# A hybrid attention step on eight cores: the first weight blocks and the norms' weights are issued from ScalarE's DMA queue

**Profile.** How to read it: one execution, slowest core, us unless ns; L and a number is a source line. 1 busy time by engine, 2 the same in 40 slices (tenths; PEclk the granted TensorE clock), 3 DMA queues, 4 the chain that set the end, 5 groups by cost and what they waited for, 6 DMA issues and landing times.

```text
span 230.6 us, 3826 instructions; the slowest of 8 cores (227.7 to 230.6 us)
## 1 busy us (share of the span) xinstructions
PE 216.6 (94%) x1572; PEld 201.4 (87%) x1572; DVE 112.5 (49%) x204; ACT 78.7 (34%) x149; POOL 59.5 (26%) x48
## 2 busy tenths in 40 slices
PE   7299999999999999999999999999999979996993
PEld 2299998999899989969899889989998869996993
DVE  0268895996483050642020569556502561249431
ACT  4379866206061040545130075104322611020310
POOL 2327410849062009347040017000000000410400
PEclk9979999999999999999999999999999999997999
DMA  5998995794798200206002390636904835970421
GB/s 109 228 366 205 297 268 195 231 293 143 217 283 204 82 1 0 94 0 207 3 0 91 102 257 9 198 89 193 259 23 155 234 133 146 304 278 6 141 92 51
DMA packets 14577, 35.65 MB, mean 155 GB/s; under 512 B 2768, under 2 KB 6736, under 8 KB 14432
## 3 DMA queue, kind: packets, MB, share of 16 engines
q1 hardware_dynamic: 14560, 35.41, 51.4%
HBM read 34.08 MB, written 1.44 MB: 154 GB/s over the span
## 4 chain that ended last, share of the span: by engine, by line
PE 85%; DMA 7%; DVE 4%; SPq 1%; ACT 1%; issue 1%; DVEq 0%
PE wide L509 15%; PE wide L510 14%; PE wide L511 14%; PE wide L535 7%; PE wide L765 6%; PE bank L535 5%; PE wide L788 5%; DMA tail<-xT 5%; PE wide L592 3%; DMA x_first<-xT 3%; PE wide L777 3%; PE bank L613 2%; PE bank L604 2%; PE wide L740 1%; PE bank L571 1%; PE bank L644 1%
## 5 line engine op out<-in xcount | busy, mean ns | idle before, releaser
L509 PE MATMUL wide<-x_hi,w_hi 128*128 128x384 f32 (+1 forms) x208 | 69.0, 332 | 5.4 <-DVE x_lo L1191 3.4
L510 PE MATMUL wide<-x_lo,w_hi 128*128 128x384 f32 (+1 forms) x208 | 66.9, 322 | 0.0
L511 PE MATMUL wide<-x_hi,w_lo 128*128 128x384 f32 (+1 forms) x208 | 66.9, 322 | 0.0
L509 PEld LDWEIGHTS wide<-x_hi,w_hi 128*128 128x128 f32 x208 | 39.7, 191 | 7.6 <-issue 5.9
L510 PEld LDWEIGHTS wide<-x_lo,w_hi 128*128 128x128 f32 x208 | 39.6, 190 | 0.0
L511 PEld LDWEIGHTS wide<-x_hi,w_lo 128*128 128x128 f32 x208 | 39.5, 190 | 0.0
L1118 POOL TENSOR_TENSOR w_lo<-w_raw,w_hi 128x1024 fp32r<-128x1024 f32 x8 | 19.2, 2406 | 34.6 <-ACT w_hi L897 34.4
L1181 POOL TENSOR_TENSOR tail<-tail 128x288 f32<-128x288 f32 x4 | 3.1, 794 | 60.4 <-ACT tail L980 60.4
L535 PEld LDWEIGHTS bank<-x_gained,w_raw 128*128 128x128 f32 x128 | 16.3, 190 | 2.3 <-issue 1.5
L535 PE MATMUL bank<-x_gained,w_raw 128*128 128x144 f32 x128 | 17.4, 289 | 0.3 <-ACT v_tok L919 0.3
L765 PE MATMUL wide<-z,w_raw 128*128 128x144 f32 x128 | 16.2, 287 | 1.0 <-DVE z L1450 1.0
(11 more groups left out here) (204 smaller groups left out, 310.3 us busy)
## 6 DMA issues: line engine op xcount, KB each, us to landing
w_raw<-w_in SPq DMA_DIRECT2D x24, 512.0 KB, 6.4
w_raw<-w_out SPq DMA_DIRECT2D x8, 512.0 KB, 8.1
w_raw<-w_gate SPq DMA_DIRECT2D x8, 512.0 KB, 5.5
w_raw<-kb_cache SPq DMA_DIRECT2D x4, 512.0 KB, 6.2
w_raw<-vb_cache SPq DMA_DIRECT2D x4, 512.0 KB, 7.8
x_first<-xT SPq DMA_DIRECT2D x3, 520.0 KB, 7.3
early<-xT SPq DMA_DIRECT2D x2, 520.0 KB, 12.0
tail<-w_ple SPq DMA_DIRECT2D x1, 1024.0 KB, 6.0
```

The source lines that it names most:

```text
L509: pe.matmul(out, hi, x_hi[:, k, columns], start=start, stop=False)
L510: pe.matmul(out, hi, x_lo[:, k, columns], start=False, stop=False)
L511: return pe.matmul(out, lo, x_hi[:, k, columns], start=False, stop=stop)
```

**Timings so far.**

| what | before |
|---|---|
| time, median of 3 (lowest to highest) | 231.69 us (231.27 to 231.73) |
| the profiled execution: its own time; span of its slowest core | 232.44 us; 230.6 us |
| TensorE busy | 216.6 us (94%) |
| ScalarE busy | 78.7 us (34%) |
| transfers of the issuing queue | 35.41 MB, 51.4% of 16 engines |

**Computes.**

```python
h = rms_norm(x, pre_norm_g)
qa, ka, va, za, qb, kb, vb, zb = split(h @ w_in)
oa = sliding_window_attention(qa, ka, va, sinks)      # ALiBi, learned sinks
ob = differential_attention(qb, kb, vb, lam)          # two softmax maps a head, per-head RMS norm
mix = concat([oa * silu(za), ob * silu(zb)]) @ w_out
h = x + rms_norm(mix, post_g)
y = h + sigmoid(h @ w_gate) * rms_norm(p @ w_ple, ple_g)
```

**Modification.** The five transfers of k0, v0 and the gains are issued by ScalarE's instruction stream, ahead of its first table load and activation, in the order k0 first parts, gains, v0 first parts, k0 rest, v0 rest. SyncE issues x slices 0 to 5 without them, then everything else as before. Sizes, buffers and semaphores are the same.

```diff
-            load_part("k0", slice(0, HEAD), head_in["k0"])
-            sp.dma_start(gain[:], gains).then_inc(gain_in, 16)
             sp.dma_start(x_raw[0][:, 0:NEAR], xT[:, 0, 0:NEAR]).then_inc(near_in, 16)
-            load_part("v0", slice(0, HEAD), head_in["v0"])
             sp.dma_start(x_raw[0][:, FAR], xT[:, 0, FAR]).then_inc(x_in[0], 16)
             load_x(1)
-            load_part("k0", slice(HEAD, KT), block_in[slot_of("k0")])
             load_x(2)
-            load_part("v0", slice(HEAD, KT), block_in[slot_of("v0")])
             for k in range(3, NX):
                 load_x(k)
...
+            def load_part(b, part, sem):
+                source = w_in[W_IN.index(b)].rearrange("p (k c) -> p k c", k=KT)
+                act.dma_start(block(b)[:, part, :], source[:, part, :]).then_inc(sem, 16)
+
+            for b in ("k0", "v0"):
+                load_part(b, slice(0, HEAD), head_in[b])
+                if b == "k0":
+                    act.dma_start(gain[:], gains).then_inc(gain_in, 16)
+            for b in ("k0", "v0"):
+                load_part(b, slice(HEAD, KT), block_in[slot_of(b)])
             act.wait_ge(warm_clear, 1)
             fetch_table(0, ACT.Copy)
             head_high("k0")
```

More of the change, by code:

```diff
@@ L439, in load_x @@
                 sp.dma_start(x_raw[k % NX], xT[:, k, :]).then_inc(x_in[k % NX], 16)
-            def load_part(b, part, sem):
-                sp.dma_start(block(b)[:, part, :], sources[b].rearrange("p (k c) -> p k c", k=KT)[:, part, :]).then_inc(sem, 16)
-            load_part("k0", slice(0, HEAD), head_in["k0"])
-            sp.dma_start(gain[:], gains).then_inc(gain_in, 16)
             sp.dma_start(x_raw[0][:, 0:NEAR], xT[:, 0, 0:NEAR]).then_inc(near_in, 16)
-            load_part("v0", slice(0, HEAD), head_in["v0"])
             sp.dma_start(x_raw[0][:, FAR], xT[:, 0, FAR]).then_inc(x_in[0], 16)
             load_x(1)
-            load_part("k0", slice(HEAD, KT), block_in[slot_of("k0")])
             load_x(2)
-            load_part("v0", slice(HEAD, KT), block_in[slot_of("v0")])
             for k in range(3, NX):
```

**Predicted.** TensorE's waits for inputs in the first 15 us were taken to bound the change's effect; overlapping delays of x slices 0 and 1 gave 231.7 + 1.3 = 233.0 us, between 230.2 and 234.8.

**Effect.** Slower: a run takes 1.2% more time than it did.

| what | before | after |
|---|---|---|
| time, median (lowest to highest) | 231.71 us (231.27 to 232.06) | 234.59 us (233.04 to 236.04), four executions each |
| ratio to before | | 1.0119, 95% interval 1.0077 to 1.0161 |
| the profiled execution: its own time; span of its slowest core | 232.44; 230.6 us | 233.04; 231.2 us |
| first far matmul of slice 0, mean of the eight cores of the profiled execution | 10.55 us | 12.57 us |
| end of the head (first matmul of the norm's sums), mean of the eight cores | 34.50 us | 36.50 us |

The kernel is 1.2% slower. The profiled execution of after is the fastest of its four, so its span shows only 0.6 us of the 2.9 us between the medians.

What follows compares the result with a forecast made beforehand.

Steps and rivals of the forecast that it cites:

- The path to the end: TensorE waits for inputs in the first 15 us, then is busy nine tenths of nearly every slice; head losses reach the end.
- Issues count for little: At the start, four issues off the x queue's way gain little: DMA engines are already 0.91 busy from 6 to 8 us.
- even sharing by bytes: At the start, two queues share engines evenly: x slice 0 completes after about 1040 KB, not 788; slice 1 2080, not 1308.
- my sum: Whole kernel: 231.7 + 1.3 = 233.0 us, the delays of x slices 0 and 1 overlapping.
- a delay of x that did not come: In the head, slice 0 about 1.2 us later, slice 1 about 3 us later, landing near 13.7 instead of 10.67.
- The loss that I described: At the start, the rest of the weights competes with x: 250 KB more cost slice 0 about 1.2 us.
- ScalarE's issues are hidden: At the start, ScalarE issues five transfers ahead of its first work, which its waits for x hide.
- The strongest way to the other side: At the start, a second queue fills latency, slice 0 lands some 2 us earlier; 229.5 us; faster by over 0.2%: chance 0.31.
- its first half: At the start, the engines' low rate is latency that a second queue fills; x slice 0 lands some 2 us earlier.

Runs made afterwards that it cites:

- the first experiments: The kernel before, unchanged, run again on the chip of the first four follow-up runs: 232.22 us over 14 executions.

**Why the prediction was right and where it was wrong.**

**The main cause.** The kernel became 1.2% slower (ratio 1.0119, interval 1.0077 to 1.0161) because the small transfers that open the head came late on ScalarE's queue. The 16 DMA engines take turns between the two queues by count of packets (one row each) and not by bytes: 30 and 30 packets between 5 and 6 us, with 0.09 MB on the x queue and 0.01 MB on the other, and 658 and 666 packets from 2 to 13 us. So a small transfer on ScalarE's queue lands just behind the large one at the same place in the x queue. On the profiled core the gains (the norm's weights, rows of 100 bytes) landed at 8.0 us instead of 3.9, behind the last 768 columns of x slice 0, its far part, with rows of 3,072 bytes, at 7.8. The first parts of v0 landed at 10.3 instead of 5.7, behind slice 1 at 10.1. TensorE's first matmul on the far part then came at 12.57 us instead of 10.55, and the head ended 2.0 us later, both as the mean of eight cores. Moving only these small transfers, and no rest of a block, gave the same waits and a ratio of 1.0105 (1.0069 to 1.0141), the whole loss within its interval.

**The path to the end: right.** I said that TensorE waits for inputs in the first 15 us and hardly afterwards, so what the head loses reaches the end. The 2.0 us at the first far matmul are 2.0 us at the head's end. The profiled execution shows only 1.0 us of it at the end, in the mean of the eight spans (230.4 us against 229.4), for two reasons. On the slowest core TensorE had waited 0.67 us for a load near the end before and no longer does. And six cores of the execution of before fell to a lower clock once more, between 208 and 216 us (0.68 from 208 to 212 us on that core), against two of after. Behind the head, the cores that fell took 195.3 us and the others 193.7 before, 194.9 and 193.5 after: such a fall costs 1.3 to 1.6 us, with either kernel. Over all executions, the mean of the eight spans was 231.0 us in the four of after and 229.1 in fourteen of before in the first experiments, 1.9 us apart, close to the head's 2.0. Why the medians lie 2.9 us apart no trace shows; two of the three executions of after that have none had mean clocks of 0.975 and 0.976, where the profiled one had 0.980.

**Issues count for little: half right.** I had said that transfers wait for engines and not for their issue, and given the earlier issue of x no gain. Slice 0's far part was issued at 1.17 us instead of 2.58, and landed 1.2 us earlier on the profiled core, at 7.8, and 0.65 us earlier in the mean of the eight. TensorE got nothing of it, since it waited for the gains and for v0's first parts.

**The step that failed: even sharing by bytes.** I let the two queues share the engines by bytes, so that slice 0 would be complete 1.2 us later and slice 1 would land at 13.7 us. They share by count of packets. The x queue, with packets of up to 4,160 bytes, got most of the bytes: slice 0's far part and slice 1 landed earlier than before, at 7.8 and 10.1 us. The late ones were the small transfers, which my sum treated as unharmed. Two terms that were wrong, a delay of x that did not come and a delay of small transfers that I had left out, gave by luck a right sign and a time in the range, 233.0 us against 234.6: a loss of 1.3 us where the medians have 2.9. Even the start of slice 1's matmuls, forecast at 16.2 us and measured at 16.36, came out by luck: slice 1 was there at 10.1 us, and TensorE took it late because the small transfers had held up the pieces before it. The loss that I described does exist in a neighbouring kernel. With the gains put back on the x queue, the near part was scaled at 4.96 us and the far part landed at 9.6, beside the rests of the weights, and the ratio was 1.0099 (1.0062 to 1.0136). Undoing one delay uncovers the other, so no half of the change is free: with only the two rests moved it was 1.0102 (1.0041 to 1.0164), for then slice 0's near part landed at 8.5 us, behind both rests.

**ScalarE's issues are hidden: right.** I said that its waits for x hide the five issues ahead of its first work. Its table load began at 3.58 us instead of 0.72, and its first real work at 4.99 instead of 3.23, yet its next step was a wait of 2.61 us, for the gains and not for x. With five unrelated small transfers issued by ScalarE instead, it was still 0.72 us or more early for slice 0's near part on every core.

**The strongest way to the other side: its first half came true for a while.** I wrote that a second queue might fill a low rate, so that x slice 0 lands 2 us earlier and the time is 229.5 us. From 6 to 12 us, the engines of the profiled core moved 320 GB/s where they had moved 232, and x slice 0 did land earlier, if by less. But the higher rate was spent on data needed later, and the wait of TensorE grew. Nor did it last: from 12 to 20 us it was 281 GB/s where it had been 326, and over the first 20 us the mean of the eight cores was 234 GB/s after and 237 before. The Trainium skill, in "DMA: Bandwidth & Descriptors", section "Rules for kernel authors", holds that spreading transfers over issuing engines doesn't help bandwidth, as they all run on the same 16 engines. Over 20 us the measurement agrees, 234 against 237 GB/s; within it, the rate came earlier.

**The clock.** TensorE was at 0.50 for longer. Two stretches, from 6 to 12 and from 12 to 20 us, on core 6 before and after (TensorE's busy time first; granted clock, DMA share and GB/s last):

```profile
6.00:12.00 6.00, 2.04 (x10) 1.73 (x11) 1.56 (x3) 2.28 (x3) 2.16 (x3) 0.96 0.97 232
12.00:20.00 8.00, 8.00 (x43) 8.00 (x42) 6.02 (x6) 6.60 (x7) 3.72 (x4) 0.82 0.94 326
...
6.00:12.00 6.00, 1.46 (x5) 1.18 (x6) 0.94 (x2) 2.24 (x4) 1.22 (x2) 0.75 0.99 320
12.00:20.00 8.00, 7.78 (x39) 7.49 (x39) 6.91 (x7) 7.09 (x8) 6.43 (x6) 0.76 0.84 281
```

With two levels, 1.2 and 2.4 GHz, a mean of 0.75 over 6 us and of 0.76 over 8 us is 2 x (0.25 x 6 + 0.24 x 8) = 6.8 us at the lower one; on core 1, with means of 0.61 and 0.66, it is 10.1. Before, the same sum is 3.4 us on core 6, and about that on every core. On core 6 the lower clock lasts from 9.0 to 15.8 us, of which 3.0 us lie behind the first far matmul, where before all 3.4 us did. So the extra lies ahead of that matmul, where TensorE mostly waits, and behind it nothing is lost: from there to the end of the head it was 23.95 us before and 23.93 after, as the mean of eight cores.

**What to carry to other kernels.**

In these kernels a transfer on a second queue didn't get half of the bytes but half of the packets, so one with short rows was the loser beside one with long rows. Where a start waits for a set of transfers, keep the set on one queue in the order of need. A second queue may raise the rate for a while and still lose, since it lets later data pass ahead. When judging it, write the two queues side by side, first transfer beside first, second beside second: where all have the same number of rows, as here, a small one on the second queue landed with the large one at its side, and a small one on the first queue let the next one wait for it. None of the seven kernels with a second queue was as fast as the one with a single queue.

**What the runs showed of the hardware that was not expected.**

- Over a stretch in which both queues have work the engines move nearly equal numbers of packets from each: 658 and 666 from 2 to 13 us, while bytes went 0.09 MB to 0.01 in one of these microseconds.
- A small transfer on ScalarE's queue landed with the large one at the same place in the x queue, both of 128 rows: the gains (12.5 KB) 0.2 us behind slice 0's far part (384 KB) on seven cores and 0.6 us on the eighth, and 0.2 us on all eight with slice 1 held back.
- The turns aren't single rows: with only the two rests on ScalarE's queue, 163 short packets went beside 98 long ones from 3 to 4 us, and the gains landed 2.6 us ahead of the second rest on core 6.
- The total packet rate is low between 4 and 6 us: 95 and 60 packets in the two microseconds on core 6, where 8 to 9 us has 139. Before, with one queue, it was 177 and 64. What limits it there is open.
- 101 KB of rows of 512 bytes and less on a second queue delayed the first far matmul by 1.5 us and the kernel by 0.45% (interval 0.08% to 0.81%).
- With slice 1 held back, slice 0's far part and the gains landed as late as 9.1 and 9.3 us with the two queues nearly empty (47 packets between 8 and 9 us on core 6, where they landed at 8.4 and 8.6). What held them back can't be seen.
